# Two routed expert layers on one core: the first layer's results written by slot and gathered per token, with four weight slots for five

**Profiler page.** How to read it: one execution, slowest core, us unless ns; L and a number is a source line. 1 busy time by engine, 2 the same in 40 slices (tenths; PEclk the granted TensorE clock), 3 DMA queues, 4 the chain that set the end, 5 groups by cost and what they waited for, 6 DMA issues and landing times. The chain is left out here.

```text
span 3454.0 us, 46196 instructions
## 1 busy us (share of the span) xinstructions
PE 3156.8 (91%) x14927; PEld 1544.3 (45%) x14928; DVE 1567.1 (45%) x2431; ACT 727.7 (21%) x1169; POOL 703.4 (20%) x917
## 2 busy tenths in 40 slices
PE   8999989987999996789969998988999999999992
PEld 4444445544665444333337773444333333333330
DVE  3322234446775123434456675344444444444444
ACT  2222223343543001011123330211011111111112
POOL 1000000000000000334510000000455545555552
PEclk9999999998999997899979998999999999999996
DMA  6201021124231124799740111221888998898885
GB/s 230 98 30 43 0 85 50 54 68 95 52 96 50 30 112 195 270 386 384 267 156 25 34 30 49 83 95 65 305 273 274 350 331 293 292 300 277 272 263 181
DMA packets 180326, 564.84 MB, mean 164 GB/s; under 512 B 18684, under 2 KB 93024, under 8 KB 143072
## 3 DMA queue, kind: packets, MB, share of 16 engines
q1 hardware_dynamic: 142864, 429.69, 32.9%
q0 software_dynamic: 34128, 127.45, 15.0%
q10 hardware_dynamic: 3240, 6.45, 0.5%
HBM read 460.27 MB, written 103.27 MB: 163 GB/s over the span
## 5 line engine op out<-in xcount | busy, mean ns | idle before, releaser
L1894 PE MATMUL gu_ps<-w_gu,second 128*64 x1648 | 741.2, 603 | 13.8 <-DVE second L1988 8.6
L1897 PE MATMUL gu_ps<-h,second 128*64 128x512 f32 x1648 | 741.2, 603 | 0.0
L1894 PEld LDWEIGHTS gu_ps<-w_gu,second 128*64 128x64 f32 x1648 | 220.1, 139 | 448.1 <-issue 436.5
L1919 PE MATMUL y_ps<-w_dn,hid_t 128*64 x824 | 379.1, 603 | 11.6 <-issue 8.7
L1922 PE MATMUL y_ps<-second,hid_t 128*64 128x512 f32 x824 | 379.1, 603 | 0.0
L1522 POOL COPY moe_idx<-moe_slot_tok 128x1 int32<-128x1 int32 x4 | 0.6, 183 | 1811.0 <-DVEq L1457 1225.0
L355 PE MATMUL front<-second,wcol 128*128 128x512 f32 x768 | 332.1, 595 | 4.8 <-ACTq L63 2.4
L1964 DVE COPY h<-w_gu 128x4096 f32 x109 | 249.6, 2290 | 96.2 <-SPq L1771 96.0
L1848 POOL DMA_INDIRECT token_sums<-second,idx_y x103 | 243.3, 2362 | 18.0 <-issue 16.9
L355 PEld LDWEIGHTS front<-second,wcol 128*128 128x128 f32 x768 | 146.4, 191 | 189.6 <-issue 189.6
L1897 PEld LDWEIGHTS gu_ps<-h,second 128*64 128x64 f32 x1648 | 220.1, 139 | 0.0
(11 more groups left out here) (453 smaller groups left out, 4780.1 us busy)
## 6 DMA issues: line engine op xcount, KB each, us to landing
w_gu<-in_w_gate_dram SPq DMA_DIRECT2D x96, 1024.0 KB, 12.8
w_gu<-in_w_up_dram SPq DMA_DIRECT2D x96, 1024.0 KB, 15.8
w_dn<-in_w_down_dram SPq DMA_DIRECT2D x96, 1024.0 KB, 10.5
wcol<-in_w_in_dram SPq DMA_DIRECT2D x12, 1024.0 KB, 5.4
qk_by_head<-stage SPq DMA_DIRECT2D x32, 384.0 KB, 3.7
qk<-qk_by_head SPq DMA_DIRECT2D x16, 768.0 KB
w_gu<-in_w_in_dram SPq DMA_DIRECT2D x20, 512.0 KB, 5.0
token_sums<-zero POOLq DMA_DIRECT2D x19, 512.0 KB, 12.6
```

The costliest lines, as they stand in the source:

```text
L1894: nc.tensor.matmul(gu_ps[0:PART, slot], x_t[:, slot, c, 0:PART], w_gu[:, bass.ds(ws, 1), :, c, :].rearrange("p o g n -> p (o g) n"), start ...
L1897: last = nc.tensor.matmul(gu_ps[PART:P, slot], x_t[:, slot, c, PART:P], st_gu[:, slot, :, c, :], start=c == 0, stop=c == C - 1)
L1919: nc.tensor.matmul(y_ps[0:PART, cs], hid_t[:, c, 0:PART], w_dn[:, bass.ds(ws, 1), c, cs].rearrange("p o n -> p (o n)"), start=c == 0, stop ...
```

**Timings so far.**

| what | value |
|---|---|
| time before, median of 3 runs | 3454.86 us (3454.85 to 3456.11) |
| span of the profiled execution | 3454.0 us |
| TensorE (PE) busy over the span | 3156.8 us (91%) |
| VectorE (DVE) / ScalarE (ACT) / GpSimd (POOL) busy | 1567.1 / 727.7 / 703.4 us |
| moved by DMA | 564.84 MB, mean 164 GB/s |
| software queue (indirect and adding transfers) | 127.45 MB, 15.0% of 16 engines' span |
| hardware queue | 429.69 MB, 32.9% |
| routing and dispatch of the first layer | about 1345 to 1397 us of the span |
| first expert stage | about 1397 to 1747 us |
| taking the sums | about 1747 to 1775 us |

**Computes.**

```python
# first expert layer: 32 experts in 4 groups, TOP_K = 2, D_EXPERT = 256
grp = argmax(g_logits); p_grp = softmax(g_logits)[grp]
top_v, top_i = top_k(e_logits[grp], 2)           # both experts of a token are in one group
combine = p_grp * softmax(top_v)
# assignments sorted by expert, each expert's rows padded to whole blocks
hb = silu(xb @ w_gate[e]) * (xb @ w_up[e])
y  = (hb @ w_down[e]) * c_pad[:, None]
out = segment_sum(y, tok_pad, num_segments=T + 1)[:T]
h = h + out                                      # h: the rows that came into the layer, before the norm
# the second block begins with
proj = h @ w_in
```

**Modification.** In the first expert layer the results are not scattered any more. ScalarE copies a block's unscaled results out of PSUM and issues a plain DMA that writes them into a new DRAM tensor `y1_d`, where a row's place is its slot. `dispatch` keeps each token's two slots and their weights on chip (`y_slot`, `y_share`; the weights are put in the order of the slots). `take_sums` starts from the rows that stayed on chip in `second`, gathers each token's two result rows by indirect DMAs of GpSimd, multiplies each by its weight and adds it on VectorE; ScalarE copies the transposed rows. The weights no longer ride with the gathered rows, so their columns in `rows1_d` and the store of them are gone, and so are the store of the plain rows in `merge` and the third part of `sum_d`. The stage's work space (`work_1`, 24 KB of each partition) is now separate from `second`, and `W1` is 4 where it was 5. Early in the kernel, `lru` clears 16 tiles of `y1_d` where it cleared 9 more tiles of `sum_d`. The second expert layer works as before.

```diff
@@ -270,14 +270,14 @@
         sp.dma_start(wgate[:, k], src[0]).then_inc(G.lru_wg, 16)
 
 
-def zero_second(pool, sum_d, n, zero, zero_out):
-
-    for t in range(T + 1):
-        at = n * (S + P) + t * P
-        pool.dma_start(sum_d[at:at + P, :], zero).then_inc(zero_out, 16)
-
-
-def lru(nc, A, G, spare, sum_d, wcol, wgate, w_low, ps):
+def zero_rows(pool, to, first, tiles, zero, zero_out):
+
+    for t in range(tiles):
+        at = first + t * P
+        pool.dma_start(to[at:at + P, :], zero).then_inc(zero_out, 16)
+
+
+def lru(nc, A, G, spare, sum_d, y_d, wcol, wgate, w_low, ps):
 
 
     ph = phase(nc)
@@ -338,10 +338,10 @@
             pool.wait_ge(cleared, 1)
             for rows in spare:
                 pool.dma_start(rows[S:S + P, :], zero[:, 0:rows.shape[1]]).then_inc(zero_out, 16)
-            zero_second(pool, sum_d, 1, zero[:, 0:D], zero_out)
+            zero_rows(pool, sum_d, S + P, T + 1, zero[:, 0:D], zero_out)
             pool.wait_ge(block_done, 2)
-            zero_second(pool, sum_d, 2, zero[:, 0:D], zero_out)
-            pool.wait_ge(zero_out, 16 * (len(spare) + 2 * (T + 1)))
+            zero_rows(pool, y_d, S * K1, NB1 - S * K1 // P, zero[:, 0:D], zero_out)
+            pool.wait_ge(zero_out, 16 * (len(spare) + T + 1 + NB1 - S * K1 // P))
 
         @block.tensor
         def _(pe):
@@ -562,6 +562,8 @@
     G.cos = sb("cos", [P, T, ROPE // 2])
     G.decay = sb("decay", [P, C])
     G.posi = sb("posi", [P, T], I32)
+    G.y_slot = sb("y_slot", [P, T, K1], I32)
+    G.y_share = sb("y_share", [P, T, K1])
     return G
 
 
...
@@ -1123,13 +1124,10 @@
                                  ).then_inc(wr_in, 16)
                     c0 += n
             for t in range(T):
-                sp.wait_ge(o_taken, t + 1)
-                sp.dma_start(sum_d[t * P:(t + 1) * P, :], G.x2[:, t, :]).then_inc(sum_out, 16)
                 sp.wait_ge(rows_ready, t + 1)
                 sp.dma_start(rows_d[t * P:(t + 1) * P, 0:D], rows[:, t % 2, :]).then_inc(row_out[t % 2], 16)
             for q in row_out:
                 sp.wait_ge(q, 16 * T // 2)
-            sp.wait_ge(sum_out, 16 * T)
 
         @block.tensor
         def _(pe):
...
@@ -1260,28 +1258,29 @@
     sp.dma_start(G.w_head[:, g], w_in[:, :, at:at + P]).then_inc(G.w_head_in[g], 16)
 
 
-def take_sums(nc, A, G, sum_d, rows, cols):
+def take_sums(nc, A, G, y_d, rows, cols, near):
+
 
     ph = phase(nc)
     with ph.ctx:
-        other = ph.sb("other", [P, T, D])
+        far = ph.sb("far", [P, T, D])
         tp = ph.ps("tp", [P, 2, C, P])
-        turned, taken, added = ph.sems("turned taken added")
-        row_in = ph.sems(" ".join(f"row_in{t}" for t in range(T)))
+        turned, taken, added, part = ph.sems("turned taken added part")
+        near_in = ph.sems(" ".join(f"near_in{t}" for t in range(T)))
+        far_in = ph.sems(" ".join(f"far_in{t}" for t in range(T)))
         block = ph.ctx.enter_context(nc.Block())
+
+        @block.gpsimd
+        def _(pool):
+            for t in range(T):
+                for k, (to, came) in enumerate(((near, near_in), (far, far_in))):
+                    nc.gpsimd.indirect_dma_start(to[:, t, :], None, y_d, bass.IndirectOffsetOnAxis(
+                        ap=G.y_slot[:, t, k:k + 1], axis=0)).then_inc(came[t], 16)
 
         @block.sync
         def _(sp):
-            for t in range(T):
-                sp.dma_start(rows[:, t, :], sum_d[t * P:(t + 1) * P, :]).then_inc(row_in[t], 16)
             for n in range(2):
                 load_head(sp, A, G, 0, n)
-
-        @block.scalar
-        def _(a):
-            for t in range(T):
-                at = S + P + t * P
-                a.dma_start(other[:, t, :], sum_d[at:at + P, :]).then_inc(row_in[t], 16)
 
         @block.tensor
         def _(pe):
@@ -1293,20 +1292,26 @@
                     last = nc.tensor.transpose(tp[:, t % 2, c, :], rows[:, t, c * P:(c + 1) * P], G.ident[:])
                 last.then_inc(turned, 1)
 
+        @block.scalar
+        def _(a):
+            for t in range(T):
+                a.wait_ge(turned, t + 1)
+                nc.scalar.activation(cols[:, :, t * P:(t + 1) * P], tp[:, t % 2], ACT.Copy).then_inc(taken, 1)
+
         @block.vector
         def _(v):
             d = nc.vector
 
-            def take(t):
-                v.wait_ge(turned, t + 1)
-                d.tensor_copy(cols[:, :, t * P:(t + 1) * P], tp[:, t % 2]).then_inc(taken, 1)
-
-            for t in range(T):
-                v.wait_ge(row_in[t], 32)
-                d.tensor_tensor(rows[:, t, :], rows[:, t, :], other[:, t, :], ALU.add).then_inc(added, 1)
-                if t:
-                    take(t - 1)
-            take(T - 1)
+            def add(t, k, of):
+                return d.scalar_tensor_tensor(out=rows[:, t, :], in0=of[:, t, :], scalar=G.y_share[:, t, k:k + 1],
+                                              in1=rows[:, t, :], op0=ALU.mult, op1=ALU.add)
+
+            for t in range(T):
+                v.wait_ge(near_in[t], 16)
+                add(t, 0, near).then_inc(part, 1)
+                v.wait_ge(far_in[t], 16)
+                v.wait_ge(part, t + 1)
+                add(t, 1, far).then_inc(added, 1)
 
 
 def route1(nc, A, G, lg):
...
@@ -1503,15 +1510,15 @@
             if scores is None:
                 for e in range(W_EARLY, W1):
                     load_expert(sp, G, e, e)
-            sp.wait_ge(dense_ready, 1)
-            with nc.allow_non_contiguous_dma("weights by row"):
-                sp.dma_start(rows_d[0:S, D:D + E].rearrange("(t p) e -> p t e", p=P), dense[:]).then_inc(dense_out, 16)
             if scores is not None:
+                sp.wait_ge(dense_ready, 1)
+                with nc.allow_non_contiguous_dma("weights by row"):
+                    sp.dma_start(rows_d[0:S, D:D + E].rearrange("(t p) e -> p t e", p=P), dense[:]).then_inc(dense_out, 16)
                 for t in range(T):
                     sp.wait_ge(G.sh_added, t + 1)
                     sp.dma_start(sum_d[t * P:(t + 1) * P, :], G.h[:, t, :]).then_inc(sum_out, 16)
                 sp.wait_ge(sum_out, 16 * T)
-            sp.wait_ge(dense_out, 16)
+                sp.wait_ge(dense_out, 16)
 
         @block.gpsimd
         def _(pool):
@@ -1521,10 +1528,11 @@
             for b in range(2):
                 g.tensor_copy(G.idx[:, b:b + 1], G.slot_tok[:, b:b + 1]).then_inc(idx_ready, 1)
             pool.wait_ge(idx_ready, 2)
-            pool.wait_ge(dense_out, 16)
+            if scores is not None:
+                pool.wait_ge(dense_out, 16)
             g.tensor_tensor(G.mark[:], G.tok[:, 0:2], G.tok[:, 0:2], ALU.add).then_inc(idx_ready, 1)
             for b in range(2):
-                g.indirect_dma_start(G.xb[:, b, :], None, rows_d, bass.IndirectOffsetOnAxis(
+                g.indirect_dma_start(G.xb[:, b, 0:rows_d.shape[1]], None, rows_d, bass.IndirectOffsetOnAxis(
                     ap=G.idx[:, b:b + 1], axis=0)).then_inc(G.xb_in[b], 16)
 
         @block.tensor
...
@@ -1586,11 +1594,6 @@
                                        G.e[:, :, k:k + 1].to_broadcast([P, T, E]), ALU.is_equal))
                 st.join()
                 st(d.tensor_tensor(m, hots[0], hots[1], ALU.add))
-                for k in range(K):
-                    st(d.tensor_tensor(hots[k], hots[k], G.w[:, :, k:k + 1].to_broadcast([P, T, E]), ALU.mult))
-                    st.join()
-                d.tensor_tensor(dense[:], hots[0], hots[1], ALU.add).then_inc(dense_ready, 1)
-                v.wait_ge(dense_ready, 1)
             st.join()
             for t in range(T):
                 ins = d.tensor_tensor(before[:, t + 1, :], before[:, t, :], m[:, t, :], ALU.add)
@@ -1685,9 +1688,23 @@
                 shared_gate(nc, G, v, 3)
                 for t in range(T):
                     shared_add(nc, G, v, t)
-
-
-W1, W2, W_EARLY = 5, 4, 2
+            else:
+
+                st(d.tensor_copy(G.y_slot[:], slot[:]))
+                st(d.tensor_tensor(late[:, 0], G.e[:, :, 0], G.e[:, :, 1], ALU.is_gt))
+                st.join()
+                st(d.tensor_scalar(late[:, 1], late[:, 0], -1.0, 1.0, ALU.mult, ALU.add))
+                st.join()
+                for k in range(K):
+                    st(d.tensor_tensor(by_slot[:, k, 0], G.w[:, :, 0], late[:, k], ALU.mult))
+                    st(d.tensor_tensor(by_slot[:, k, 1], G.w[:, :, 1], late[:, 1 - k], ALU.mult))
+                st.join()
+                for k in range(K):
+                    st(d.tensor_tensor(G.y_share[:, :, k], by_slot[:, k, 0], by_slot[:, k, 1], ALU.add))
+                st.join()
+
+
+W1, W2, W_EARLY = 4, 4, 2
 
 
 def load_gate_up(sp, G, e, slot):
...
@@ -1845,30 +1862,35 @@
                 if others is not None:
                     pool.wait_ge(y_out[1 - slot], others)
                 g.tensor_tensor(mark_y[:, slot:slot + 1], G.tok[:, 0:1], G.tok[:, 0:1], ALU.add).then_inc(idx_y_ready, 1)
```

(88 more changed lines are left out.)

**Forecast.** The prediction took transfers to bound the first expert stage before its last load lands, and also the sums. Its terms, -8 - 5.5 - 10 + 6 = -17.5 us, gave 3437 us, range 3418 to 3456.

**Outcome.** Change in run time: +1.1%.

The change made the kernel slower: 3493.68 us (3491.86 to 3496.93, 4 runs) against 3455.49 us (3454.85 to 3460.16, 4 runs) for the kernel before, a ratio of 1.011 with a 95% interval of 1.0095 to 1.0124. The profiled executions lasted 3492.8 and 3454.0 us.

A forecast was written before the change was run, and what follows sets the result against it.

The forecast's parts named there:

- Step 1: First expert stage before the last load lands: cheaper plain writes against one expert fewer preloaded (7.7 us), net -8 us.
- Step 2: Dispatch, before the first expert stage: the gathers no longer wait for the weights by row, -5.5 us.
- Step 3: End of the first expert stage: a plain write behind the last activation replaces the last scatter, -10 us.
- Step 4: Taking the sums after the expert stage: 16 gathers through the software queue, issued one by one, partly hidden, +6 us.
- The other side: Expert stage and sums: loads late by 10 us more than gained, gathers 45 us instead of 28; 3466 us, slower 0.12.

**Why the prediction was wrong.**

The forecast was 3437 us, faster by 17.5 us, in a range of 3418 to 3456; 3493.7 us was measured, slower by 38.2 us.

**The main cause.** Four weight slots for the first layer's experts instead of five made the kernel slower. With the slot count alone changed in the kernel before, it took 3495.6 us against 3458.0, a ratio of 1.0107 (1.0091 to 1.0124). The rest of the change made it faster: with five slots, results written by slot and gathered, and only the plain rows stored and read back as before, because the stage's work space lies in their tile again, it took 3432.1 us, a ratio of 0.9926 (0.991 to 0.9943). The traces tell the same. Between the first and the last gate and up matmuls lie 24 expert steps; a step that waits for nothing takes 12.13 us, and the long ones are those above 13:

| steps, us (long ones) | five slots | four slots |
|---|---|---|
| results scattered with adding | 311.6 (3) | 355.5 (11) |
| results written by slot | 289.3 (2) | 362.0 (11) |

**How the slot costs that.** First by the order of SyncE's waits, not by the bytes. SyncE waits for expert e's slot and for the down slot of e-1 before it tells that e-1's gate and up weights have landed. With four slots those two waits end one expert later, and the word comes after VectorE wants it: the fifth expert's load was issued at 1408.08 and, by the 7.8 us that it took when it was told at once, lay there at about 1416 (an estimate from that run); VectorE was told at 1423.11. With seven eighths of the gate and up bytes left out from the fifth expert on, and the order kept, the steps stayed at 363.3 us (one run) at a DMA share of 0.56. With whole loads and the landing told before the waits they fell to 335.2 us and the kernel to 3467.8; with short loads in that order, to 299.8 us (one run). So of the 73 us between four slots and five, shorter loads alone return nothing, the order alone returns 26.8, and shorter loads in that order another 35.4: the order of the waits comes first, and the time of the loads stands right behind it. The last 10 us stay open.

What stands behind a wait in one program, a word to another engine included, is held back with it: put ahead of the two waits, the word about the fifth expert let VectorE's copy start at 1413.43 instead of 1423.11. The Trainium skill, page "DMA: Bandwidth & Descriptors", section "Anatomy of one DMA — SWDGE (gpsimd) path", says that DMA engines do not wait on semaphores, and that such a wait happens on the issuing sequencer before dispatch. SyncE's issues in these traces fit that: the sixth expert's load is issued at 1417.84, when its slot comes free, and not earlier.

Each long step also pays the clock. In the step taken apart, the granted clock behind TensorE's standstill of 3.3 us was 0.52, the level of 1.2 GHz, for about 6 us, which cost another 3; behind the other ten standstills (3.3 to 3.5 us) it was 0.50 to 0.68 for 5 us.

**Step 1, the expert steps: failed.** The prediction said that transfers bound the stage (DMA share 0.97), that at most 24 us of TensorE's waits could go, that cheaper writes would save 30 us of DMA time, and that the missing slot would cost one preloaded expert, 7.7 us at 410 GB/s; net -8. The price of the slot is the step that failed: it was reckoned in bytes, and what held VectorE was the order of SyncE's waits. That loads would start one expert later was said, but got no price of its own. The slot alone made the steps 43.9 us longer on the old path and 72.7 us on the new one; the whole step came out at +50.4 us instead of -8. The gain was there where the slots suffice: with five, the new path of the results took the steps from 311.6 to 289.3 us, 22.3 of the 24. That the cheaper transfers did this, and not GpSimd's shorter chain of work, is argued and not shown; the 1.5 us per block that the prediction gave them does not follow from its two queue rates, by which 0.52 MB cost 0.7 us less, though the last write of the stage took 2.1 us less of the DMA engines than the last scatter. And how the terms add up to -8 was not worked out.

The trace of the kernel before had a sign of it. VectorE waited 88.3 us there for SyncE's word, though that row does not tell whether SyncE itself waited for a release or for a landing, and SyncE's first issues behind the preload come at the ends of blocks (gate and up loads of the sixth and the seventh expert, then the down load of the sixth; timeline of SyncE):

```profile
1411.88 0.33 SPq L1695 DMA_DIRECT2D w_gu<-in_w_gate_dram  x1
...
1421.61 0.33 SPq L1695 DMA_DIRECT2D w_gu<-in_w_gate_dram  x1
...
1426.30 0.33 SPq L1700 DMA_DIRECT2D w_dn<-in_w_down_dram  x1
```

**Step 2, dispatch: the term was right, a second one was missed.** -5.5 was said for the wait for the weights by row; -8.5 us was measured for routing and dispatch. In the kernel with the new path and five slots, where that wait is gone and the preload is as before, the stretch took 60.2 us instead of 65.7, the 5.5 said. The rest is the missed part, one expert less to preload ahead of the first gathers (that they then meet fewer transfers is argued, not shown). The slot count alone took the stretch to 59.2 us, so the two parts do not simply add.

**Step 3, the stage's end: right.** For a plain write behind the last activation that lands in 3 us, -10 was said; -9.7 us was measured (23.4 to 13.8 us). The last plain write is issued 0.2 us behind the activation's end, where the scatter was issued 4.4 us behind it, and lands after 2.7 us, where the scatter took 6.0. From the landing to the next stage another 3.3 us pass, where it was 5.0.

**Step 4, taking the sums: a little too dear.** +6 was said, +3.7 us measured. GpSimd issues a gather every 1.25 us (0.95 and a gap of 0.30), where about 1.35 was estimated, but a gather is not as slow as the software queue's old mean of 267 GB/s: the 16 gathers of the sums moved 8.39 MB in 65.1% of the engines' time from 1784 to 1816 us, 403 GB/s. The slow part of the mean was the adding scatter.

**The other side.** The rival forecast, 3466 us, named four slots as too few for runs of small experts, with loads that come late by 10 us more than they gain, and gathers of 45 us. Its first half had the right place, but it was the word of the load that came late, and by more; its second half did not happen, as the sums took 32.8 us.

**What was not the change.** In the profiled executions the kernel after reaches the routing 4.7 us later. In the kernel before with four slots, where the code up to there is the same, it is 3.95 us. In the kernel after some 4 us of it arise in the attention stage, and there, from 806 to 816 us, the granted clock was 0.97 in the profile of the kernel before and 0.50 in those of the kernel after and of all five variants. Since the clearing of the tiles is unchanged in the kernel before with four slots, it is not the cost of clearing seven more; with one profile of each kernel, what set the clock there stays open.

**What to carry to other kernels.**

Before a buffer is given up, read the program of the engine that fills it line by line: which release it waits for, and which word to others stands behind that wait. The price of a slot then shows up as late steps and not as bytes. A high DMA share does not say that bytes are the limit: at 0.85 here, shorter gate and up loads alone returned nothing. Cutting the bytes and keeping the waits is the run that tells, and cutting them again once the waits are in order tells what stood behind. And a change of two parts should be timed as two: here one part was worth -0.74%, and the other took that and 1.1% more.

**What the runs showed of the hardware.**

- Adding scatters are dear in DMA time. The last one of the expert stage before, alone on the DMA engines, took 30.1% of them over 11.4 us for 0.52 MB, 3.4 us or 153 GB/s; the plain write in its place took 18.8% over 6.8 us, 1.3 us or 410 GB/s. Beside the weight loads, from 1340 to 1720 us of the kernel after, gathers moved 357 GB/s of engine time (12.06 MB in 33.8 us) and plain writes 406 GB/s (9.88 MB in 24.3 us). If the 26 gathers of the kernel before in that window (128 rows of 4224 bytes each, 14.1 MB) ran at the same 357, 39 us, the remaining 10.9 MB of adding scatters took 54 us, 202 GB/s: an estimate from these rows. By the Trainium skill, page "DMA: Bandwidth & Descriptors", section "SWDGE vs HWDGE vs iDMA", adding during a transfer is to be had from GpSimd's queue only; the traces have it there, and the plain writes in ScalarE's own hardware queue.
- A standstill of TensorE of 3.3 us was followed by pairs of matmuls 0.85 us apart instead of 0.43 for about 6 us, so this wait cost nearly double. In all eleven long steps of the stage a standstill of 3.30 to 3.54 us was followed by a granted clock of 0.50 to 0.68 (the 5 us from 1.4 us after TensorE resumed), while steps without one, from 1495 to 1517 and from 1615 to 1690 us, ran at 1.00.
